# Stick-breaking attention: logarithms of heads 0 and 1 moved between the score exponentials, softplus of head 0 moved between the magnitudes

## The edit

ScalarE takes the logarithms of heads 0 and 1 behind their exponentials, ahead of the copy of the first values, and the exponential of head 0 ahead of the evacuation of the last projection. VectorE takes the softplus of head 0 behind the magnitudes of heads 0 and 1, and that of head 1 behind the magnitudes of heads 2 and 3. TensorE's list is the same.

```diff
+            def logarithm(s):
+                act.wait_ge(z_exp, s + 1)
+                nc.scalar.activation(t[s][:, :], t[s][:, :], ACT.Ln, bias=1.0).then_inc(log_ready, 1)
+
             act.wait_ge(w_in, w0 + 16)
             nc.scalar.copy(up_v[:, :, :], raw_v[:, :, :]).then_inc(hi_ready, 1)
             evacuate(0, 6)
@@
             copy_scores(0)
             copy_scores(1)
+            exp(0)
             evacuate(3, 7)
-            exp(0)
             exp(1)
+            logarithm(0)
+            logarithm(1)
             act.wait_ge(projected, p0 + 5)
             nc.scalar.copy(v[:, 0:2, :].rearrange("p i n -> p (i n)"), k.bank[6][:, :]).then_inc(v_sb, 1)
             copy_scores(2)
@@
             nc.scalar.copy(v[:, 2:4, :].rearrange("p i n -> p (i n)"), k.bank[7][:, :]).then_inc(v_sb, 1)
-            for s in range(HEADS):
-                act.wait_ge(z_exp, s + 1)
-                nc.scalar.activation(t[s][:, :], t[s][:, :], ACT.Ln, bias=1.0).then_inc(log_ready, 1)
+            logarithm(2)
+            logarithm(3)
@@
-            for s in range(HEADS):
-                magnitudes(s)
+            magnitudes(0)
+            magnitudes(1)
             softplus(0)
+            magnitudes(2)
+            magnitudes(3)
             softplus(1)
             arguments(0)
             softplus(2)
```

## What the kernel has to compute

```python
def stick_breaking_mixer(q, k, v):
    ...
    def block(i):
        ...
        z = jnp.einsum('bhtd,bhsd->bhts', qb, k).astype(jnp.float32) * scale
        mask = s_idx[None, :] < t[:, None]
        log_rest = jnp.where(mask, jax.nn.log_sigmoid(-z), 0.0)
        rcs = lax.cumsum(log_rest, axis=3, reverse=True)
        between = jnp.pad(rcs[..., 1:], ((0, 0), (0, 0), (0, 0), (0, 1)))
        log_a = jnp.where(mask, jax.nn.log_sigmoid(z) + between, 0.0)
        a = jnp.where(mask, jnp.exp(log_a), 0.0)
        return jnp.einsum('bhts,bhsd->bhtd', a.astype(v.dtype), v)
```

## Baseline

| what | us |
|---|---|
| median of three runs | 2108.65 |
| the profiled execution's own time | 2105.66 |
| its span in the profile | 2103.9 |
| PE busy | 1971.3 (94%) |
| DVE busy | 1624.5 (77%) |
| ACT busy | 1229.7 (58%) |
| the stick-breaking scores' first softplus read by PE, start | 1878.79 |
| the last weighing matmuls of the stage, start and length | 1910.91 and 2.37 |

### Profiler output for the unedited kernel

How to read it: one execution, slowest core, us unless ns; L and a number is a source line. 1 busy time by engine, 2 the same in 40 slices (tenths; PEclk the granted TensorE clock), 3 DMA queues, 4 the chain that set the end, 5 groups by cost and what they waited for, 6 DMA issues and landing times. The chain is left out here.

```text
span 2103.9 us, 28949 instructions
## 1 busy us (share of the span) xinstructions
PE 1971.3 (94%) x10110; PEld 1554.5 (74%) x10110; DVE 1624.5 (77%) x1848; ACT 1229.7 (58%) x1317; POOL 272.7 (13%) x168
## 2 busy tenths in 40 slices
PE   7979899967999999999999999999999898989898
PEld 5657688745887878788887878788888576667776
DVE  6552541478999999999999999999999665644786
ACT  4434432225677777777777777777777434643551
POOL 0102044001011111110201111110111200000100
PEclk9989999988999999999999999999999999999999
DMA  6232233356999999999999999999999642001221
GB/s 210 61 99 62 67 99 100 140 204 251 315 383 379 369 389 366 388 373 381 367 388 361 385 373 380 381 370 385 371 380 366 218 101 80 21 31 61 61 65 78
DMA packets 201645, 518.45 MB, mean 246 GB/s; under 512 B 22102, under 2 KB 81662, under 8 KB 201228
## 3 DMA queue, kind: packets, MB, share of 16 engines
q1 hardware_dynamic: 191388, 482.70, 62.7%
q0 software_dynamic: 9360, 34.08, 6.2%
q10 hardware_dynamic: 832, 0.80, 0.1%
HBM read 494.43 MB, written 28.88 MB: 249 GB/s over the span
## 5 line engine op out<-in xcount | busy, mean ns | idle before, releaser
L1836 PE MATMUL bank<-moe_upper,x_hi 128*128 128x512 f32 x1536 | 628.3, 409 | 2.0 <-DVE x_hi L1988 2.0
L1838 PE MATMUL bank<-moe_upper,x_hi 128*128 128x512 f32 x1536 | 608.2, 396 | 0.0
L1911 ACT CAST moe_upper<-beyond 128x2048 fp32r<-128x2048 f32 x192 | 366.0, 1907 | 154.4 <-PE bank L1838 151.2
L1994 DVE TENSOR_TENSOR beyond_lower<-beyond,moe_upper 128x2048 fp32r<-128x2048 f32 x192 | 436.5, 2287 | 21.9 <-ACT moe_upper L1911 20.0
L1838 PEld LDWEIGHTS bank<-moe_upper,x_hi 128*128 128x128 f32 x1536 | 290.4, 189 | 70.3
L1836 PEld LDWEIGHTS bank<-moe_upper,x_hi 128*128 128x128 f32 x1536 | 288.9, 188 | 72.2 <-issue 2.2
L1837 PE MATMUL bank<-beyond_lower,x_hi 128*128 128x512 f32 x768 | 303.7, 395 | 0.0
L1911 ACT CAST moe_upper<-mixed_t 128x2048 fp32r<-128x2048 f32 x96 | 183.0, 1907 | 83.8 <-PE bank L1838 77.1
L1994 DVE TENSOR_TENSOR above_lower<-above,moe_upper 128x2048 fp32r<-128x2048 f32 x96 | 219.4, 2287 | 10.2 <-ACT moe_upper L1911 8.6
L1994 DVE TENSOR_TENSOR mixed_t_lower<-mixed_t,moe_upper 128x2048 fp32r<-128x2048 f32 x96 | 218.3, 2287 | 11.3 <-ACT moe_upper L1911 11.2
L1911 ACT CAST moe_upper<-above 128x2048 fp32r<-128x2048 f32 x96 | 183.0, 1907 | 66.2 <-PE bank L1838 66.2
(11 more groups left out here) (617 smaller groups left out, 3368.0 us busy)
## 6 DMA issues: line engine op xcount, KB each, us to landing
beyond<-in_w_exp_in_dram SPq DMA_DIRECT2D x128, 1024.0 KB, 7.4
mixed_t<-in_w_exp_in_dram SPq DMA_DIRECT2D x64, 1024.0 KB, 7.7
above<-in_w_exp_in_dram SPq DMA_DIRECT2D x64, 1024.0 KB, 7.5
beyond<-in_w_exp_out_dram SPq DMA_DIRECT2D x64, 1024.0 KB, 8.6
mixed_t<-in_w_exp_out_dram SPq DMA_DIRECT2D x32, 1024.0 KB, 6.8
above<-in_w_exp_out_dram SPq DMA_DIRECT2D x32, 1024.0 KB, 9.0
ahead<-in_w_in_dram SPq DMA_DIRECT2D x23, 512.0 KB, 5.2
ahead<-in_w_in_dram SPq DMA_DIRECT2D x3, 1536.0 KB, 7.0
```

Source lines behind the costliest of these rows:

```text
L1836: nc.tensor.matmul(to, hi[:, f, :], upper[u][:, t, cols], start=f == 0 and not biased, stop=False)
L1838: done = nc.tensor.matmul(to, lo[:, f, :], upper[u][:, t, cols], start=False, stop=f == NK - 1)
L1911: nc.scalar.copy(upper[h % SPLIT][:, :, :], ring[s][:, :, :]).then_inc(hi_ready, 1)
L1994: nc.vector.tensor_tensor(lower[s][:, :, :], ring[s][:, :, :], upper[h % SPLIT][:, :, :].bitcast(F32), ALU.subtract).then_inc(lo_ready, 1)
```

## A guess before measuring

TensorE was taken to set the stage's end, its wait hanging on ScalarE; 7.25 us of wait plus 3.0 us of clock, 10.2 us off 2108.65 us, gave 2098.5 us, range 2094 to 2102.5 us.

## Timing with the edit

Change in run time: -0.39%.

The changed kernel took 2098.51 us (median of ten runs, 2096.5 to 2102.22), the kernel before 2107.32 us (ten runs, 2103.51 to 2109.78). The ratio is 0.9961, with a 95% interval of 0.9951 to 0.9971: 8.2 us less by the ratio, 6.1 to 10.3 us (the two medians differ by 8.8 us). The profiled execution has a span of 2097.1 us.

What follows compares the result with a forecast made beforehand.

Steps and rivals of the forecast that it cites:

- The wait: TensorE, ahead of head 0's sum: the 7.25 us wait for the first softplus, hung on ScalarE's late logarithm, goes.
- The clock behind the wait: TensorE, sum of head 0: with no idling it takes 5.3 instead of 8.3 us, 3.0 us more gained.
- The sum: Whole kernel: 7.25 + 3.0 = 10.2 us off 2108.65 us, giving 2098.5 us; the next stage moves up too.
- The fit into ScalarE's idle time: ScalarE, before the copy at 1863.28: a table load and two logarithms of 1.19 us each end near 1863.0.
- The added table loads: ScalarE: two more loads, 2.56 us, cost nothing; logarithms 2 and 3 end near 1876.3, ahead of their use.
- The rival: ScalarE's score copies of heads 2 and 3 come late, TensorE's wait stays, 2.56 us added: 2111.2 us; slower had chance 0.02.

## Afterwards

### Why the prediction was right

**The wait.** The prediction said that TensorE set the end of the stage, and that its 7.25 us wait for the first softplus would go. It did: in the changed kernel the first sum starts at 1875.24, right behind the last value matmul (1875.11). This is the main cause of the gain: 7.4 of the 10.43 us by which the stage got shorter. The prediction hung the wait on ScalarE, and took it for granted that VectorE would be free for the first softplus. That second half is needed too: with the logarithms early but VectorE's old order, 2.29 us of wait came back, and the stage was 3.99 us longer than with both orders changed. The wait follows the softplus, not the logarithm alone.

**The clock behind the wait.** It said that the sum of head 0 would take 5.3 instead of 8.3 us, as TensorE no longer idles. It takes 5.22 us at a granted clock of 1.00, against 8.27 us at a mean of 0.64 before. That mean hides two levels: the clock was at half for the first 6.1 us of the sum and full behind, and half of 6.1 us is the 3.05 us lost. That the clock is the reason, and not the place in the order, was shown with the old order and the wait filled by matmuls whose results nobody reads: the granted clock stayed at 1.00, the sum took 5.33 us, and the stage got 3.03 us shorter although the softplus came as late as ever. The page "TensorE: Matmul & The Clock Gate" of the Trainium skill, in its part on the HAM clock gate, gives two levels, 1.2 GHz when idle and 2.4 GHz when busy. The trace agrees: it shows granted clocks of 0.50 and 1.00, and the same two matmuls took 2.04 us behind the wait and 1.02 us without it, a factor of 2.0.

**The sum.** The forecast took 7.25 us of wait and 3.0 us of clock, 10.2 us, off the stage; counted from its first load to the next stage's, it got 10.43 us shorter (81.40 to 70.97 us), of which 7.4 us are the wait and 3.05 us the clock. The stages behind kept their length (189.64 and 189.44 us), as forecast. For the whole kernel the forecast was 2098.5 us and the median 2098.51 us. That they meet to 0.01 us is luck: the forecast took off from 2108.65 us, the median of three runs, while ten runs gave 2107.32 us and a later set of fifteen 2108.71 us, and the ratio of the runs says 8.2 us less (6.1 to 10.3), so that the stage's 10.43 us lie just past the far end.

The 2 us between the stage's gain and the kernel's lie outside the stage, and no run shows their cause. The code ahead of the stage is the same in all kernels, yet in five profiles the stage began between 1831.57 and 1838.87 us, and the part behind it took 188.86 to 190.68 us. The three latest starts are all in kernels with the early logarithms, so a cost of the change ahead of the stage is possible. An estimate, which takes the rest of the execution as fixed, puts each start back to the median run by adding what the median lies above the profiled execution: 1832.86 + 1.66 = 1834.5 us before (1835.9 us by the set of fifteen), 1836.69 - 0.41 = 1836.3 us changed, and for the three other kernels 1834.5 to 1836.0 us. By it most of the spread is between executions; a difference of up to 2 us between the kernels is not ruled out. The stage itself repeats far better: from its start to the first sum the kernel before took 45.93 us, and 45.85 us with the wait filled.

**The fit into ScalarE's idle time.** It said that two logarithms and a table load would end just ahead of the copy of the values. They ended 0.24 us ahead. It counted on the exponential of head 0 moving ahead of the evacuation of the last projection. The arithmetic was right, but that move is not needed: with the exponential put back, the logarithms ended 1.1 us later and the stage took 70.95 us, as against 70.97 us.

**The added table loads.** Two were forecast, 2.56 us in all, at no cost, since the late logarithms would be ready before their use. Head 2's is ready 3.4 us before VectorE takes it up. The page "ScalarE: Activation LUTs" of the Trainium skill, under "What ACT_TABLE_LOAD costs", gives about 2.66 us for a switch, a load of 1283 ns and a drain of about 1380 ns. This trace shows the load (1.28 us), but the logarithm starts at 1864.46, 1.30 us behind the load's start at 1863.16, and the load follows the exponential's end by 0.02 us. The measurement decides: a switch between two back-to-back activations costs 1.32 us here.

**The rival.** The forecast's way to a slower kernel, 2111.2 us, needed ScalarE's copies of the scores of heads 2 and 3 to come late. They wait 1.76 us for TensorE before and after the change, so they came as early as TensorE allowed. Even with the logarithms in front of them ending 1.1 us later, 0.96 us of that wait was left.

### What to carry to other kernels

Where the engine that bounds a stage waits for a chain through two others, look for idle time of these two earlier in the stage, and start the first heads' chain there; added table loads cost nothing as long as ScalarE's later results are not waited for. Reorder every engine of the chain: with ScalarE's list changed alone, 3.99 of the 10.43 us were missing. Count a wait of TensorE at more than its length: here 7.25 us of idling cost 3.0 us more behind it, half of the time that the work behind it ran at the lower clock. Judge a change of half a per cent by the length of its own stage as well as by the total.

### What the runs showed of the hardware that was not expected

A wait of only 2.29 us already lowered TensorE's clock, in the one profile of a kernel with such a wait (the changed kernel with VectorE's old order). The clock fell to half about 1.9 us after the last matmul ended, just ahead of the sum, and came back about 3.1 us into it, so the sum took 6.79 instead of 5.22 us: 1.57 us lost, half of those 3.1 us. In the wait of 7.25 us it fell about 3.0 us after the last matmul ended and came back 6.1 us into the sum, which lost 3.05 us. In both, the loss is set by how long the work behind the wait ran at half the clock; two waits do not show how that depends on the length of the wait. Waits of 0.29 and 0.71 us in these profiles lowered nothing. Filling all but 0.29 us of the wait with matmuls whose results nobody reads kept the clock at 1.00.
